# Values projected first, a row tile at a time between the turns of x, with the loads at the start in another order

**Trace summary.** How to read it: one execution, slowest core, us unless ns; L and a number is a source line. 1 busy time by engine, 2 the same in 40 slices (tenths; PEclk the granted TensorE clock), 3 DMA queues, 4 the chain that set the end, 5 groups by cost and what they waited for, 6 DMA issues and landing times.

```text
span 1472.0 us, 22496 instructions
## 1 busy us (share of the span) xinstructions
PE 1298.9 (88%) x8892; PEld 782.0 (53%) x8892; DVE 400.6 (27%) x745; ACT 353.8 (24%) x575; POOL 88.0 (6%) x146
## 2 busy tenths in 40 slices
PE   6999999969999998876999999969988778888783
PEld 5857545746767675554888875533333333333331
DVE  2013365534444435432010113431111100111103
ACT  2023334425545445643000002210100000000000
POOL 3000000020000002000000000001110100010000
PEclk9999999989999989998999999979999989999987
DMA  6114200069999989999851123089999999999985
GB/s 233 57 57 138 86 1 0 0 173 330 376 347 358 369 308 378 386 386 319 288 201 57 58 87 159 29 320 426 424 426 425 426 427 425 426 426 425 427 377 196
DMA packets 119641, 395.96 MB, mean 269 GB/s; under 512 B 17075, under 2 KB 25284, under 8 KB 107250
## 3 DMA queue, kind: packets, MB, share of 16 engines
q1 hardware_dynamic: 109506, 380.41, 66.5%
q0 software_dynamic: 5984, 11.18, 2.2%
q10 hardware_dynamic: 4048, 2.93, 0.6%
HBM read 386.06 MB, written 16.27 MB: 273 GB/s over the span
## 4 chain that ended last, share of the span: by engine, by line
PE 75%; issue 7%; SPq 6%; DMA 6%; DVE 3%; ACT 2%; ACTq 0%; POOLq 0%; DVEq 0%
PE ps L1136 16%; PE ps L961 8%; PE ps L654 8%; PE ps L1159 7%; PE ps L657 5%; PE ps L784 5%; PE ps L964 4%; PE ps L1023 4%; DMA arena<-in_cache_k 4%; SPq L378 3%; SPq L370 2%; PE ps L795 2%; PE ps L817 2%; PE ps L1147 1%; PE ps L704 1%
## 5 line engine op out<-in xcount | busy, mean ns | idle before, releaser
L1136 PE MATMUL ps<-arena 128*64 128x512 f32 x512 | 252.9, 652 | 68.1 <-issue 66.8
L1137 PE MATMUL ps<-arena 128*64 128x512 f32 x512 | 253.3, 653 | 0.0
L1136 PEld LDWEIGHTS ps<-arena 128*64 128x64 f32 x512 | 74.1, 150 | 213.6 <-issue 211.3
L784 PE MATMUL ps<-ident,arena 128*128 128x128 f32 x1024 | 145.3, 286 | 27.7 <-DMA arena<-in_cache_k 21.5
L784 PEld LDWEIGHTS ps<-ident,arena 128*128 128x128 f32 x1024 | 114.3, 145 | 96.6 <-issue 65.7
L1367 ACT ACTIVATE arena<-ps 128x512 f32<-128x512 f32 x192 | 108.2, 595 | 168.5 <-PE ps L784 168.5
L961 PE MATMUL ps<-mixers,arena 128*128 128x272 f32 x512 | 121.9, 399 | 8.2 <-DMA arena<-in_w_in 8.2
L654 PE MATMUL ps<-mixers,arena 128*128 128x272 f32 x512 | 121.0, 397 | 0.5 <-DVE mixers L1514 0.5
L961 PEld LDWEIGHTS ps<-mixers,arena 128*128 128x128 f32 x512 | 99.0, 194 | 29.5 <-DMA arena<-in_w_in 8.6
L654 PEld LDWEIGHTS ps<-mixers,arena 128*128 128x128 f32 x512 | 97.8, 192 | 21.2 <-DVE mixers L1514 0.6
L1774 DVE COPY arena<-ps 128x512 f32<-128x512 f32 x64 | 44.2, 690 | 173.2 <-PE ps L784 173.2
(11 more groups left out here) (341 smaller groups left out, 1349.0 us busy)
## 6 DMA issues: line engine op xcount, KB each, us to landing
arena<-in_cache_k SPq DMA_DIRECT2D x256, 256.0 KB, 5.2
arena<-in_cache_v SPq DMA_DIRECT2D x256, 256.0 KB, 5.1
arena<-in_w_gate_exp SPq DMA_DIRECT2D x32, 2048.0 KB, 32.1
arena<-in_w_up_exp SPq DMA_DIRECT2D x32, 2048.0 KB, 36.6
arena<-in_w_down_exp SPq DMA_DIRECT2D x22, 2048.0 KB, 37.4
mixers<-in_w_down_exp SPq DMA_DIRECT2D x10, 2048.0 KB, 37.2
arena<-in_w_in SPq DMA_DIRECT2D x7, 2048.0 KB, 10.3
arena<-in_w_in SPq DMA_DIRECT2D x8, 1024.0 KB, 14.2
```

The lines of the kernel that those rows point to most:

```text
L784: last = turn(ps[:, TURN + j % 2, P * c:P * c + P], kring[n % 3][:, j, P * c:P * c + P], ident[:, :])
L1136: mm(ps[0:BLK, 1 + u, :], own, wgv[w][:, k, :], start=k == 0, stop=k == KD - 1)
L1137: last = mm(ps[BLK:P, 1 + u, :], own, wuv[w][:, k, :], start=k == 0, stop=k == KD - 1)
```

**Timings so far.**

| | before |
|---|---|
| device time, median of 3 (lowest, highest) | 1478.27 us (1473.29, 1479.63) |
| the profiled execution: time, span | 1473.73 us, 1472.0 us |
| TensorE busy | 1298.9 us (88%) |
| VectorE, ScalarE busy | 400.6 us (27%), 353.8 us (24%) |
| TensorE's granted clock, mean | 0.943 of full speed |
| DMA, mean | 269 GB/s |

**Reference program.**

```python
def mixer_inputs(x, norm1_w, w_in, q_norm_w, k_norm_w, lb):
    h = rms_norm(x, norm1_w) @ w_in              # x: (1, 512, 1024) and (8, 4, 1024); w_in: (1024, 5632)
    sizes = (SB_WIDTH, SB_WIDTH, SB_WIDTH, HG_WIDTH_K, HG_WIDTH_K, HG_WIDTH_V, HG_WIDTH_V, D_MODEL)
    q_sb, k_sb, v_sb, q_hg, f_hg, i_hg, g_hg, gate_a, gate_b = jnp.split(h, cumsum(sizes), axis=-1)   # 512 each, gates 1024
    q_sb = rms_norm(q_sb.reshape(B, T, SB_HEADS, SB_HEAD_DIM), q_norm_w)
    k_sb = rms_norm(k_sb.reshape(B, T, SB_HEADS, SB_HEAD_DIM), k_norm_w)
    ...
def sb_prompt(q, k, v, bias):                    # 8 heads of 64, blocks of 128 queries
    ...
        z = jnp.einsum('bqhd,bkhd->bhqk', q[:, lo:hi], k[:, :hi]).astype(jnp.float32) * scale + b
        a = stick_breaking_weights(z, mask).astype(v.dtype)
        outs.append(jnp.einsum('bhqk,bkhd->bqhd', a, v[:, :hi]))
...
q, k, v, hq, hf, hk, hi, hg, ga, gb = mixer_inputs(xp, ...)          # the prompt; the same for the samples xs
o_sb = sb_prompt(q, k, v, sb_bias[l])                                # samples: sb_decode over 4096 cached rows
o_hg, s_p = hgrn2_chunked(hq, hf, hk, hi, zeros)
xp = mixer_output(xp, o_sb, o_hg, hg, ga, gb, hg_norm_w[l], w_branch_a[l], w_branch_b[l], w_out[l])
xp = channel_mixer(xp, ...)                                          # 32 experts, top 2 of 8 in the top group
```

**Patch.** Chunk v comes first, then q and k. On TensorE the turns of row tile i+1 stand ahead of v's job for tile i, so that a job waits for its own tile's `hT` only; the turned tiles use banks 0 to 3 of PSUM, which the projection's jobs leave free. SyncE asks for tiles 0 and 1 of x, then the first chunk's weights, then tiles 2 to 4, the page table and the other weights. ScalarE asks for the norm's weight only ahead of the roots, loads its function table before that, and asks for the seven small loads after the roots. The heads' sums stand at other jobs, three jobs instead of two are done ahead of the attention, and `FILL` is laid out anew for the 15 jobs left.

```diff
--- before.py
+++ after.py
@@ -252,13 +252,15 @@
 
 
 
-        CHUNKS = [("cols", qT), ("cols", kT), ("rows", vtok), ("cols", hqT), ("rows", ftok), ("rows", itok),
+        CHUNKS = [("rows", vtok), ("cols", qT), ("cols", kT), ("cols", hqT), ("rows", ftok), ("rows", itok),
                   ("cols", gT)]
         JOBS = [(c, j) for c, (kind, _) in enumerate(CHUNKS) for j in range(4 if kind == "cols" else NT)]
         CHUNK_END = [max(n for n, (c, _) in enumerate(JOBS) if c == cc) + 1 for cc in range(len(CHUNKS))]
         QKV = CHUNK_END[2]
-
-        FILL = [(0, 13), (4, 12), (4, 9), (3, 19), (4, 10), (4, 18), (4, 9), (4, 11)]
+        IN_AT = [512 * c for c in (2, 0, 1, 3, 4, 5, 6)]
+
+        AHEAD = QKV + 3
+        FILL = [(0, 12), (3, 12), (3, 9), (9, 12), (3, 9), (3, 18), (3, 9), (3, 12)]
 
         def filled(h, slot):
 
@@ -266,13 +268,13 @@
             end = first_step + FILL[h][slot]
             own = []
             while first_step < end:
-                n, k0 = QKV + 2 + first_step // KD, first_step % KD
+                n, k0 = AHEAD + first_step // KD, first_step % KD
                 k1 = min(KD, k0 + end - first_step)
                 own.append((n, k0, k1))
                 first_step += k1 - k0
             return own
 
-        assert sum(sum(f) for f in FILL) == KD * (len(JOBS) - QKV - 2)
+        assert sum(sum(f) for f in FILL) == KD * (len(JOBS) - AHEAD)
         TURN, ZB, VB, WB = 0, 2, 6, 7
         HX, HY, HU = 3, 4, 5
         HG_PHASES = 25
@@ -331,13 +333,16 @@
 
         @block.sync
         def _(sp):
-            for i in range(NT):
+            for i in range(2):
+                sp.dma_start(xt[0:ROWS[i], i, :], x_tok[i]).then_inc(S(f"x_loaded_{i}"), 16)
+            sp.dma_start(wring[:, 0], w_in[:, :, IN_AT[0]:IN_AT[0] + 512]).then_inc(S("w_in_0"), 16)
+            for i in range(2, NT):
                 sp.dma_start(xt[0:ROWS[i], i, :], x_tok[i]).then_inc(S(f"x_loaded_{i}"), 16)
             sp.dma_start(pages[0:1, :], a["page_table"].rearrange("(o b) n -> o (b n)", o=1)).then_inc(S("page_table"), 16)
-            for c in range(len(CHUNKS)):
+            for c in range(1, len(CHUNKS)):
                 if c >= 3:
                     sp.wait_ge(S("projected"), CHUNK_END[c - 3])
-                sp.dma_start(wring[:, c % 3], w_in[:, :, 512 * c:512 * c + 512]).then_inc(S(f"w_in_{c % 3}"), 16)
+                sp.dma_start(wring[:, c % 3], w_in[:, :, IN_AT[c]:IN_AT[c] + 512]).then_inc(S(f"w_in_{c % 3}"), 16)
                 if c == 5:
 
                     sp.wait_ge(S("projection_out"), QKV)
@@ -628,7 +633,8 @@
             turn = nc.tensor.transpose
 
             pe.wait_ge(S("constants"), 1)
-            for i, r in enumerate(ROWS):
+            def turn_x(i):
+                r = ROWS[i]
                 pe.wait_ge(S("x_normed"), i + 1)
                 for kk in range(2):
                     n = 2 * i + kk
@@ -636,9 +642,8 @@
                         pe.wait_ge(S("hT"), n - 3)
                     for c in range(4):
                         cols = xt[0:r, i, :].rearrange("p (m k) -> p k m", k=KD)[:, 4 * kk + c, :]
-                        last = turn(ps[:, 4 + n % 4, P * c:P * c + r], cols, ident[0:r, 0:r])
+                        last = turn(ps[:, n % 4, P * c:P * c + r], cols, ident[0:r, 0:r])
                     last.then_inc(S("x_turned"), 1)
-            pe.wait_ge(S("hT"), 2 * NT)
 
             def project(n, k0=0, k1=KD):
 
@@ -648,6 +653,8 @@
                     pe.wait_ge(S(f"w_in_{c % 3}"), 16 * (c // 3 + 1))
                 if n >= 2 and k0 == 0:
                     pe.wait_ge(S("projection_out"), n - 1)
+                if c == 0:
+                    pe.wait_ge(S("hT"), 2 * j + 2)
                 for k in range(k0, k1):
                     if CHUNKS[c][0] == "cols":
                         for hf in range(2):
@@ -675,13 +682,17 @@
                                   start=True, stop=True)
                     last.then_inc(S("head_sums"), 1)
 
-            for n in range(8):
+            turn_x(0)
+            for i in range(1, NT):
+                turn_x(i)
+                project(i - 1)
+            for n in range(NT - 1, QKV - 2):
                 project(n)
             head_sums(0)
-            for n in range(8, QKV):
+            for n in range(QKV - 2, QKV + 1):
                 project(n)
             head_sums(1)
-            for n in range(QKV, QKV + 2):
+            for n in range(QKV + 1, AHEAD):
                 project(n)
 
             pe.wait_ge(S("heads_normed"), 2 * CT)
@@ -1211,14 +1222,8 @@
             def load(dst, src, signal):
                 act.dma_start(dst, src).then_inc(S(signal), 16)
 
+            nc.scalar.preload_act_table_set("natural_log_exp_and_others")
             load(w1c[:, :], a["norm1_w"][0].rearrange("(p k) -> p k", k=KD), "w1_loaded")
-            for j, name in enumerate(("q_norm_w", "k_norm_w", "hg_norm_w")):
-                for e in range(2):
-                    load(qkg[64 * e:64 * e + 64, j:j + 1], a[name][0].rearrange("(p o) -> p o", o=1), "small_loaded")
-            load(bias8[:, :], a["sb_bias"].to_broadcast([P, H]), "small_loaded")
-
-
-            nc.scalar.preload_act_table_set("natural_log_exp_and_others")
             act.wait_ge(S("constants"), 1)
             for i, r in enumerate(ROWS):
                 act.wait_ge(S(f"x_loaded_{i}"), 16)
@@ -1230,6 +1235,11 @@
                 act.wait_ge(S("row_logs1"), i + 1)
                 fn(rstd[0:r, i:i + 1], rstd[0:r, i:i + 1], ACT.Exp, scale=-0.5).then_inc(S("row_roots"), 1)
 
+            for j, name in enumerate(("q_norm_w", "k_norm_w", "hg_norm_w")):
+                for e in range(2):
+                    load(qkg[64 * e:64 * e + 64, j:j + 1], a[name][0].rearrange("(p o) -> p o", o=1), "small_loaded")
+            load(bias8[:, :], a["sb_bias"].to_broadcast([P, H]), "small_loaded")
+
             def projection_out(n):
                 c, j = JOBS[n]
                 kind, dst = CHUNKS[c]
@@ -1259,13 +1269,13 @@
                     act.wait_ge(S("norm_logs"), 4 * m + c + 1)
                     fn(rs[m][:, c, :], rs[m][:, c, :], ACT.Exp, scale=-0.5).then_inc(S("head_roots"), 1)
 
-            for n in range(8):
+            for n in range(QKV - 2):
                 projection_out(n)
             head_roots(0)
-            for n in range(8, QKV):
+            for n in range(QKV - 2, QKV + 1):
                 projection_out(n)
             head_roots(1)
-            for n in range(QKV, QKV + 2):
+            for n in range(QKV + 1, AHEAD):
                 projection_out(n)
 
 
@@ -1511,7 +1521,7 @@
                 for kk in range(2):
                     n = 2 * i + kk
                     dve.wait_ge(S("x_turned"), n + 1)
-                    v.tensor_tensor(hT[:, 4 * kk:4 * kk + 4, P * i:P * i + r], each(ps[:, 4 + n % 4, :], 4)[:, :, 0:r],
+                    v.tensor_tensor(hT[:, 4 * kk:4 * kk + 4, P * i:P * i + r], each(ps[:, n % 4, :], 4)[:, :, 0:r],
                                     w1c[:, 4 * kk:4 * kk + 4].unsqueeze(2).to_broadcast([P, 4, r]), ALU.mult
                                     ).then_inc(S("hT"), 1)
 
@@ -1542,9 +1552,9 @@
                 for c in range(CT):
                     head_scaled(m, xT, c)
 
-            dve.wait_ge(S("projection_out"), 4)
+            dve.wait_ge(S("projection_out"), CHUNK_END[1])
             head_norm(0, qT)
-            dve.wait_ge(S("projection_out"), 8)
+            dve.wait_ge(S("projection_out"), QKV)
             head_norm(1, kT)
             for i, r in enumerate(ROWS):
                 dve.wait_ge(S("k_turned_rows"), i + 1)
```

**Forecast.** The prediction took TensorE to bound the stretch where the change acts, its first projection starting only at 19.15 us. Savings of 3.5 us at the start and 1.3 us in the attention gave 1478.3 - 4.8 = 1473.5 us, range 1467 to 1480.

**Outcome.** New time over old: 0.9965, so close to no change.

The changed kernel takes 1473.28 us, median of 20 runs (1466.59 to 1479.76), against 1478.95 us (20 runs, 1473.29 to 1484.52) of the kernel before: ratio 0.9965, 95% interval 0.9953 to 0.9978, by the ratio some 5.2 us less (3.3 to 7.0). A later comparison of the two gave 0.9971 (0.9953 to 0.9988). The profiled execution of after took 1475.6 us and its span is 1473.9 us, 1.9 us **longer** than the profiled span of before; so the pair of traces must be read stage by stage.

A forecast was written before the change was run, and what follows sets the result against it.

The forecast's parts named there:

- The first v matmul at 12.3 us: Start: first projection waits only for tile 0 and the first 2 MB of weights, in at 11.5 to 13.5 us, say 12.3.
- The next tiles' ladder: Start: one row tile's product, eight rounds of 0.86 us or 6.9 us, is enough to hide the next tile's ladder.
- 3.5 us saved at the start: First projection: 12.3 us plus 3.3 us of turns gives 15.6 us against 19.15 us, saving 3.5 us.
- turns of 3.3 us between the products: Turns of tiles 2 to 4 still run between products: 1.16 us per full tile, about 1 us for samples, 3.3 together.
- the forecast 4.8: Whole kernel: sum of 3.5 us at the start and 1.3 us in the attention, 4.8 us saved.
- 1.3 us in the attention: Attention, head 3: TensorE's 1.25 us stall behind ScalarE's copy, where samples follow full tiles, goes.
- The rival: Attention: shorter fills no longer cover softplus and losses; 7.4 us return as stalls, about 1481 us; no chance of its own.
- The shift should arrive at the end: Later stages start by what TensorE has finished, so the 4.8 us should reach the kernel's end: 1478.3 to 1473.5 us.

**Why the prediction was right in the time and off in its parts.**

**The outcome and its main cause.** Forecast 1473.5 us, measured 1473.28. The kernel is 5.2 us faster (ratio 0.9965, interval 0.9953 to 0.9978), and one pair of traces has 4.9 us where the prompt's attention ends (the last matmul of the eight heads' remains starts at 291.1 us instead of 296.0). The main cause is the start: TensorE's first projection waited until 19.15 us for the ladder of roots, scalings and turns (transposes) of all five row tiles, and ScalarE began that ladder only at 7.6 us because it issued seven small loads first; with them moved, alone, it began at 4.6 us. Two parts of the change shorten that wait, each without the other. Clear of stretches in which TensorE is granted half its clock, and of a slow first product, moving the seven loads (and the function table's load) alone brings the attention's end from 294.3 to 291.3 us, 3.0 us; putting chunk v first, its products between the turns, with the loads left in front, brings it from 292.8 to 290.1, 2.7 us (both kernels with the new fills). Together they give not 5.7 but 4.0 us (292.8 to 288.8), since they cut the same wait. The new fills, with three jobs instead of two ahead of the attention, give the rest, 1.5 us: 5.5 us in all at full clock.

**The first v matmul at 12.3 us: right.** It came at 12.27 us, released by its weights. The next tiles' ladder was hidden behind products of 6.87 us, as forecast, and the turns left between them took 0.88, 0.89 and 0.99 us, 2.8 us instead of 3.3.

**3.5 us saved at the start (first product at 12.3 us, turns of 3.3 us between the products, against 19.15 us): the step that failed.** The sum priced every product at TensorE's full speed, the 6.9 us that a product takes in the middle of the kernel. The first one took 9.21 us. TensorE had run 3.65 us of turns and then idled 1.2 us, and its matmuls came every 0.85 us until 15.85 us, every 0.43 us later: 1.2 GHz, then 2.4. In the kernel before the slow phase fell on turns that waited for VectorE anyway (358 ns each on average for the first 32 full ones, 272 ns for the turns of k later). With TensorE kept busy by unused transposes from 1.7 us on, the first product took 7.13 us, so 2.1 of the 2.3 us were the clock. So the start was worth 19.15 - 12.27 - 2.8 - 2.3 = 1.8 us instead of 3.5; at the turns of k ahead of the attention, 136.18 us after and 130.74 before, with a job of 7.37 us more ahead of them after, the trace shows 130.74 + 7.37 - 136.18 = 1.9.
The Trainium skill says on this, in "TensorE: Matmul & The Clock Gate", Part 1, "What's actually happening", that the slow start of one kernel differs from run to run ("it's run-variable"). The runs agree: the same kernel's first product took 9.21 us in one trace and 8.67 in another.

**What made up for it.** The trace of the kernel before lost 1.7 us to half clock at 136 to 142 us, shortly behind the 1.4 us in which TensorE waits for k's rows; the trace of the changed kernel lost nothing there. The wait of 1.4 us stands in all eight traces taken, such a stretch behind it in five, and it is absent in one trace of the changed kernel and there in the other. So it is not tied to the change, and it is as large as the mis-sized term; 1.9 us at the start, 1.3 in the attention and this 1.7 make the 4.9 us, and that they came out near the forecast 4.8 is partly luck. The medians, of 20 runs each, average over such stretches. The parts that the change accounts for in this pair, 1.9 + 1.3 = 3.2 us, lie just below the interval of 3.3 to 7.0 us of the measured gain; what the rest of the 5.2 us is stays open. Slow stretches at the start of the old order may be part of it; that is not shown.

**1.3 us in the attention: right.** The stall of 1.25 us in which TensorE waited for ScalarE's copy in head 3 is gone, since the samples' short job now runs ahead of the scores. With three jobs ahead of the attention and the new fills alone, the attention ended 1.5 us earlier.

**The rival, fills a round shorter in seven heads (in one of them by two) that come back as 7.4 us of stalls: it did not come.** The eight rounds moved ahead cost nothing: TensorE waits 0.2 us in all for VectorE's losses, in the kernel with the new fills alone too.

**"The shift should arrive at the end": in the medians it does, in the pair of traces it does not.** The profiled span of after is 1.9 us longer than that of before, although it is 4.9 us ahead at the end of the attention. From 320 to 720 us, in the cached pages' stage, TensorE was granted 0.96 of its clock before and 0.94 after, and the rest of the span behind the attention is 1176.0 and 1182.8 us. Over all eight traces the rest is 1176.0, 1177.1 and 1180.5 us for the three with 0.96, 1181.7 us with 0.95, and 1182.8 to 1185.3 us for the four with 0.94. The low clock came in kernels without v first (only the loads moved, only the new fills) and the high one in a kernel with it (the changed one with the loads put back), so v first alone does not decide it. What sets the clock of that stage in one execution stays open.

**What the sum did not split.** The forecast put the gain of the start down entirely to the first projection no longer waiting for tiles 2 to 4 and gave the moved loads no price. They would have brought 3.0 us with no new order at all; on top of them v first adds 0.9 to 1.2 us at full clock (290.0 to 289.1 or 288.8, as the 0.3 us of its first product that are not clock are left in or taken off), and in the two traces of the changed kernel its slow first product took 2.3 and 1.8 us of that back. A slow stretch of 1.7 us also fell on the start in two of the four traces of kernels in the old order, so whether v first gains on average beside the moved loads stays open: the kernel with the loads moved and the new fills, without v first, took 1475.81 us (0.9975, 0.9956 to 0.9994), the changed one beside it 1474.16 us (0.9971, 0.9953 to 0.9988). Asking for the weights earlier without v first was not tried.

**What to carry to other kernels.**

Before reordering an engine's work at the start, look at what its ladder waits for: seven load issues of 0.6 to 0.9 us each, 5.0 us together, on the engine that computes the first roots cost 3.0 us, because the first tile itself landed at 4.5 us, and moving them needed no new order. Two cures of one wait don't add: 3.0 and 2.7 us alone made 4.0 together. Allow for half clock in a first burst of matmuls behind sparse or idle time, and read it from the spacing of the weight loads: here it cost 2.3, 1.8 and 1.0 us in three traces with v first, and in the old order nothing in two traces and 1.7 us in the other two. For changes of a few microseconds compare a milestone behind the changed stage and subtract half-clock stretches by windows: one trace's span can point the other way.

**What the runs showed of the hardware.**

- The granted clock column shows 1.00 while the matmuls run at half speed at the very start: in the changed kernel from 12.27 to about 16 us they come every 0.85 us, later every 0.43 us.
- Stretches of some 3.4 us at half clock, that cost 1.7 us each, come in some executions of the same code and not in others (140 to 146 us in one of two traces of the changed kernel), and in two of the four traces of kernels that start with q such a stretch fell on that product's first microseconds (16 to 20 and 20 to 24 us).
- With the small loads moved behind the roots more data came in within 20 us: 6.56 MB instead of 5.93 when that alone was changed; 6.61 and 6.33 MB in the two traces of the changed kernel, and 5.99 MB with the loads put back in it. The Trainium skill, in "DMA: Bandwidth & Descriptors", Specifications, puts the smallest transfer for full rate at 512 B; the traces agree in direction, with 656 packets under 512 B instead of 865 in the first of these pairs. But among the kernels with the loads moved the number of such packets does not order the bytes (656 with 6.56 MB, 254 with 6.61, 248 with 6.33), and with TensorE kept busy the rate fell to 135 GB/s for half a microsecond at 5 us with 244 of them, so the small loads are not the only cause of the dips.
